# Sample latent attention: values one round later, three output steps in its last round, rotary buffers freed by scores, value weights at another address

**Profiler page.** How to read it: one execution, slowest core, us unless ns; L and a number is a source line. 1 busy time by engine, 2 the same in 40 slices (tenths; PEclk the granted TensorE clock), 3 DMA queues, 4 the chain that set the end, 5 groups by cost and what they waited for, 6 DMA issues and landing times.

```text
span 1498.8 us, 23935 instructions
## 1 busy us (share of the span) xinstructions
PE 1419.3 (95%) x9592; PEld 1263.2 (84%) x9592; DVE 793.8 (53%) x1471; ACT 572.3 (38%) x1021; POOL 112.5 (8%) x211
## 2 busy tenths in 40 slices
PE   6999999999999998879998999999999999999994
PEld 6988899876676665449997798999999989999994
DVE  4474553154655665544787243323444457745677
ACT  3056421126555564442355133313544114403343
POOL 1000000000000402720000200000010001000000
PEclk9999999999999999999999999999999899999997
DMA  6110031230000225735565230123343212114562
GB/s 209 45 39 33 29 100 54 95 117 13 13 1 2 71 76 149 221 125 163 171 202 200 99 113 30 57 53 62 57 63 59 84 50 79 58 41 134 174 204 101
DMA packets 59488, 136.60 MB, mean 91 GB/s; under 512 B 8985, under 2 KB 37882, under 8 KB 58610
## 3 DMA queue, kind: packets, MB, share of 16 engines
q1 hardware_dynamic: 49298, 113.68, 23.5%
q0 software_dynamic: 10080, 21.39, 6.2%
HBM read 121.53 MB, written 13.50 MB: 90 GB/s over the span
## 4 chain that ended last, share of the span: by engine, by line
PE 86%; DVE 6%; issue 3%; ACT 3%; DMA 1%; SPq 1%; POOLq 0%; POOL 0%; ACTq 0%; DVEq 0%
PE ps L543 15%; PE ps L544 15%; PE ps L545 15%; PE ps L597 4%; PE ps L598 4%; PE ps L599 4%; PE ps L930 4%; PE ps L942 2%; PE ps L971 2%; PE ps L1101 2%; PE ps L2792 1%; PE ps L1585 1%; PE ps L2801 1%; PE ps L2796 1%; DMA x_raw<-in_xT 1%
## 5 line engine op out<-in xcount | busy, mean ns | idle before, releaser
L543 PE MATMUL ps<-x_hi,w_hi 128*128 128x352 f32 x1416 | 471.8, 333 | 16.1 <-DVE w_lo L491 11.4
L545 PE MATMUL ps<-x_hi,w_lo 128*128 128x352 f32 x1416 | 457.4, 323 | 0.0
L544 PE MATMUL ps<-x_lo,w_hi 128*128 128x352 f32 x1416 | 457.2, 323 | 0.0
L543 PEld LDWEIGHTS ps<-x_hi,w_hi 128*128 128x128 f32 x1416 | 268.4, 190 | 26.6 <-issue 13.4
L544 PEld LDWEIGHTS ps<-x_lo,w_hi 128*128 128x128 f32 x1416 | 269.3, 190 | 2.3 <-issue 1.2
L545 PEld LDWEIGHTS ps<-x_hi,w_lo 128*128 128x128 f32 x1416 | 268.0, 189 | 0.0
L485 ACT ACTIVATE w_hi<-w_raw 128x1024 fp32r<-128x1024 f32 (+1 forms) x107 | 123.3, 1152 | 299.1 <-PE ps L545 188.8
L491 DVE TENSOR_TENSOR w_lo<-w_raw,w_hi 128x1024 fp32r<-128x1024 f32 (+1 forms) x107 | 143.5, 1342 | 64.5 <-ACT w_hi L485 64.1
L597 PE MATMUL ps<-mx_hi,w_hi 128*128 128x352 f32 x480 | 158.4, 330 | 1.5 <-DVE mx_lo L686 1.2
L598 PE MATMUL ps<-mx_lo,w_hi 128*128 128x352 f32 x480 | 154.8, 323 | 0.0
L599 PE MATMUL ps<-mx_hi,w_lo 128*128 128x352 f32 x480 | 154.8, 322 | 0.0
(11 more groups left out here) (448 smaller groups left out, 1827.9 us busy)
## 6 DMA issues: line engine op xcount, KB each, us to landing
w_raw<-in_w_out SPq DMA_DIRECT2D x48, 640.0 KB, 3.9
w_raw<-in_w_in SPq DMA_DIRECT2D x59, 512.0 KB, 3.7
page<-in_cache_mla SPq DMA_DIRECT2D x128, 128.0 KB, 2.6
kvs<-in_mem_cache SPq DMA_DIRECT2D x16, 512.0 KB, 5.5
x_res<-in_xT SPq DMA_DIRECT2D x24, 176.0 KB, 2.3
x<-x_next POOLq DMA_DIRECT2D x3, 1408.0 KB, 7.2
x_res<-x SPq DMA_DIRECT2D x24, 176.0 KB, 2.4
w_mem<-in_w_mem SPq DMA_DIRECT2D x2, 2048.0 KB, 10.6
```

The lines of the kernel that those rows point to most:

```text
L543: pe.matmul(out, w_hi[:, u % 2, kk], x_hi[:, k, chunk(c)], start=(k == 0), stop=False)
L544: pe.matmul(out, w_hi[:, u % 2, kk], x_lo[:, k, chunk(c)], start=False, stop=False)
L545: mm = pe.matmul(out, w_lo[:, u % 2, kk], x_hi[:, k, chunk(c)], start=False, stop=(k == KX - 1))
```

**Starting point.**

| | before |
|---|---|
| time, median of 3 (lowest to highest) | 1504.31 us (1504.06 to 1507.35) |
| profiled execution: time, span | 1500.38 us, 1498.8 us |
| mean granted TensorE clock | 0.984 of full speed |
| TensorE busy in matmuls | 1419.3 us, 95% of the span |
| VectorE, ScalarE busy | 793.8 us (53%), 572.3 us (38%) |
| chain that ended last, by engine | PE 86%, DVE 6%, issue 3%, ACT 3%, DMA 1%, SyncE's queue 1% |
| DMA | 136.60 MB, mean 91 GB/s |

**Reference program.**

```python
def mla_sample_attend(q_lat, q_rope, latent, k_rope, lat_pool, rope_pool, page_table, e):
    def page_step(carry, pt):
        lat = lat_pool[e, pt]
        kr = rope_pool[e, pt]
        s = _mla_scores(q_lat, q_rope, lat, kr)
        return _softmax_accumulate(carry, s, lat), None
    ...
    carry, _ = lax.scan(page_step, init, page_table.T)
    s_self = _mla_scores(q_lat, q_rope, latent, k_rope)
    s_self = jnp.where(causal, s_self, -jnp.inf)
    m, l, acc = _softmax_accumulate(carry, s_self, latent)
    return (acc / l[..., None]).astype(q_lat.dtype)

# even_sublayer
    o_lat = mla_sample_attend(q_lat, q_rope, latent, k_rope, lat_pool, rope_pool, page_table, e)
    y_a = jnp.einsum('bthc,chv->bthv', o_lat, w_uv).reshape(B, T, W_A)
    ...
    mixed = jnp.concatenate([y_a * jax.nn.silu(g_a), h_b * jax.nn.silu(g_b), y_m * jax.nn.silu(g_m)], axis=-1)
    return mixed @ w_out, latent, k_rope, h_last, new_buf
```

**Modification.** The values of round `e - 1` now run in round `e`, behind that round's transposes and ahead of the next scores (in rounds 4 and 9 ahead of the transposes). The first three output steps run inside round 9, around its transposes and its values. The wait for the last `mx` parts moves from the projection's start to its third block of tokens. GpSimd's rotary transfers wait for scores (`ss_z`) in place of values; the page transfers' wait is as it was. `w_uv` gets another address and is loaded behind the third set of pages, and the rotary queries' copies move into the prompt's attention.

```diff
-        w_uv = place("w_uv", [P, 2, H, 64], S0 + 5120)
-        lat_tm = place("lat_tm", [SM, LAT], at["w_uv"])
+        w_uv = place("w_uv", [P, 2, H, 64], at["vm"] - 2048)
+        lat_tm = place("lat_tm", [SM, LAT], S0 + 9216)
@@ sp_residual
             if l == 0:
-                sp.wait_ge(ya_done, 2)
+                sp.wait_ge(ss_o, 9)
@@ act_out_projection, dve_out_projection
-            for n in range(len(STEPS)):
+            for n in range(3 if l == 0 else 0, len(STEPS)):
@@ pe_out_projection
-            if l == 0:
-                pe.wait_ge(mxs_ready, HI_BEFORE[1])
-            for n in range(len(STEPS)):
+            for n in range(3 if l == 0 else 0, len(STEPS)):
+                if l == 0 and n == KX * LAST:
+                    pe.wait_ge(mxs_ready, HI_BEFORE[1])
                 pe_step(pe, l, n)
@@ dve_between
-            if n == 46:
+            if n == 44:
+                for q in (1, 2, 3):
+                    v.mark(dve.tensor_copy(qsr[32 * q:32 * q + 32, :, :, :], qsr[0:ROPE, :, :, :]))
+                v.settle()
+                dve.tensor_copy(col(1), eps[:, 0:1]).then_inc(l96_in, 1)
+            elif n == 46:
                 dve_qbd(dve, v, 0)
@@ pe_mla_sample
+                    if n == 2:
+                        pe.wait_ge(o_done, len(PARTS))
...
             for e in range(10):
                 if e + 1 < 10:
                     turn(e + 1)
+                if e in (4, 9):
+                    values(e - 1)
+                if e == 9:
+                    pe.wait_ge(mxs_ready, KM)
+                    pe_step(pe, 0, 0)
                 transposes(e)
+                if e and e not in (4, 9):
+                    values(e - 1)
                 if e + 1 < 10:
                     scores(e + 1)
-                values(e)
-                if e in (4, 9):
-                    values_out(e // 5)
+                if e == 5:
+                    values_out(0)
+            pe_step(pe, 0, 1)
+            values(9)
+            pe_step(pe, 0, 2)
+            values_out(1)
@@ act_mla_sample
             for e in range(10):
                 if e + 1 < 10:
                     units(e + 1)
+                if e == 9:
+                    act_hi(act, W_OUT[0] + 1)
                 evacuate(e)
-                act_mx_hi(act, 0, e)
-                if e + 1 < 10:
+                if e < 9:
+                    act_mx_hi(act, 0, e)
                     exps(e + 1)
                 if e == 8:
+                    act_mx_hi(act, 0, 9)
                     act_hi(act, W_OUT[0])
-                if e in (4, 9):
-                    act.wait_ge(olT_z, e // 5 + 1)
+                if e == 9:
+                    act_hi(act, W_OUT[0] + 2)
+                    act_hi(act, W_OUT[0] + 3)
+                if e in (5, 9):
+                    act.wait_ge(olT_z, e // 5 + e // 9)
                     act.activation(flat(olT[:, :, :]), ps[:, 7, P:3 * P], ACT.Copy).then_inc(olT_ev, 1)
@@ dve_mla_sample
+            def finish(g): ...    (reciprocal and scaling of sp_acc, as before)
+            def out_of(g): ...    (product into mx, as before)
             maxima(0)
-            for e in range(10):
-                if e + 1 < 10:
-                    units(e + 1)
+            for e in range(9):
+                units(e + 1)
                 dve_mx_lo(dve, 0, e)
-                if e + 1 < 10:
-                    maxima(e + 1)
-                accumulate(e)
+                if e:
+                    accumulate(e - 1)
+                if e == 5:
+                    finish(0)
+                maxima(e + 1)
+                if e == 5:
+                    out_of(0)
                 if e == 8:
+                    dve_mx_lo(dve, 0, 9)
                     dve_lo(dve, W_OUT[0])
...
+            accumulate(8)
+            dve_lo(dve, W_OUT[0] + 1)
+            dve_step(dve, v, 0, 0)
+            dve_lo(dve, W_OUT[0] + 2)
+            dve_step(dve, v, 0, 1)
+            accumulate(9)
+            finish(1)
+            dve_lo(dve, W_OUT[0] + 3)
+            dve_step(dve, v, 0, 2)
+            out_of(1)
@@ SyncE, page transfers of round r
-                if r == 0:
+                if r == 2:
+                    sp.wait_ge(o_ready, len(PARTS))
+                    sp.wait_ge(gout_done, 64)
                     sp.dma_start(w_uv[:, :, :, :], x["w_uv"]).then_inc(tbl_in, 16)
@@ GpSimd, rotary transfers of round r
                 elif r >= 3:
-                    gp.wait_ge(ss_o, 5 * ((r - 3) // 4) + 2 + (r - 3) % 4)
+                    gp.wait_ge(ss_z, 5 * ((r - 3) // 4) + 2 + (r - 3) % 4)
```

More of the change, by code:

```diff
@@ L251, in build @@
         ropeT = [ropeT0, ropeT1, ropeT2]
-        w_uv = place("w_uv", [P, 2, H, 64], S0 + 5120)
-        lat_tm = place("lat_tm", [SM, LAT], at["w_uv"])
+        w_uv = place("w_uv", [P, 2, H, 64], at["vm"] - 2048)
+        assert at["w_uv"] <= at["kmT"]
+        lat_tm = place("lat_tm", [SM, LAT], S0 + 9216)
         assert at["lat_tm"] <= S0 + 10240
@@ L1778, in accumulate, with finish, out_of @@
                 v.settle()
+            def finish(g):
+                v.then(dve.reciprocal(col(3), col(3)))
+                dve.tensor_scalar(sp_acc[:, :], sp_acc[:, :], col(3), None, ALU.mult).then_inc(ol_ready, 1)
+            def out_of(g):
+                dve.wait_ge(ya_z, g + 1)
+                for r in range(2):
+                    out = mx[64 * r:64 * r + 64, 0:4, T + 16 * g:T + 16 * g + 16]
+                    ins = dve.tensor_tensor(out, out, ps[64 * r:64 * r + 64, 7, 0:64].rearrange(
+                        "p (m c) -> p m c", m=4), ALU.mult)
+                    if r == 0:
+                        v.mark(ins)
+                ins.then_inc(ya_done, 1)
             maxima(0)
-            for e in range(10):
-                if e + 1 < 10:
-                    units(e + 1)
+            for e in range(9):
+                units(e + 1)
                 dve_mx_lo(dve, 0, e)
-                if e + 1 < 10:
-                    maxima(e + 1)
-                accumulate(e)
+                if e:
[5 more added lines that the diff above has]
+                    out_of(0)
                 if e == 8:
+                    dve_mx_lo(dve, 0, 9)
                     dve_lo(dve, W_OUT[0])
[L1790 to L1798, removed]
-                        if r == 0:
-                            v.mark(ins)
-                    ins.then_inc(ya_done, 1)
+            accumulate(8)
[8 more added lines that the diff above has]
+            out_of(1)
         def pe_chunk_turn(pe, n):
```

**After the run.** Change in run time: +0.77%.

The change made the kernel slower. Its median is 1515.08 us (1513.25 to 1518.43) against 1504.18 us (1502.71 to 1507.35) for the kernel before in the same runs: 1.0077 times as long, with a 95% interval of 1.0063 to 1.0092, or 10.9 us by the medians (whose own ratio is 1.0072). The direction was forecast, the size was not: the prediction had 1508.5 us with a range up to 1515.

The account below looks back on a forecast made before the run. The prediction took the chain of waits around the change to run through TensorE. From 1504.3 us, gains of about 11 us and costs of about 16 us summed to 1509 us; it predicted 1508.5 us, from 1499 to 1515.

Parts of the forecast that it names:

- The main cause: Sample rounds: page buffers still freed by values, now about 5 us later, so TensorE stalls for page transfers.
- The size of the page waits: TensorE's page rounds: stalls of 6 us in each of two rounds and some 2 us between groups.
- a stall of 6 us in the fourth and in the last page round: TensorE waiting for pages: about 4 us for the first half and 2 us for the second, in each round.
- one of 2 us in the round between the two groups of sequences: TensorE waiting for pages in the round between groups: some 2 us of cost.
- 2 us more for the first projection with `w_uv`: First output projection: waits 2 us more, since ScalarE copies its operand behind the next exponentials.
- The step that failed: Sample rounds: values put ahead of the scores cover TensorE's 3.6 us wait for VectorE's copies of transposed pages.
- the 7 us that the prediction booked for the sample rounds: TensorE's sample rounds: 3.6 us wait for VectorE's copies covered, 3.3 us rotary wait removed; about 7 us gained.
- The other half: Sample rounds: rotary buffers freed by the scores remove TensorE's single 3.3 us wait for rotary pages.
- The covered wait: Sample rounds: TensorE's 3.6 us wait for VectorE's copies of transposed pages, to be covered by values ahead of scores.
- The last round: End of scores to first output step: 10.6 us before, estimated 6 us after; some 2 us gained in all.
- the first of the moved steps would wait for the splits: First output step still waits for maxima, exponentials and splits of activations and weights; estimated 6 us behind the scores.
- Readying the rotary queries earlier: Rotary queries ahead of the sample rounds: readying them earlier gains 1 to 2 us.

**Why the prediction was right in direction and wrong in size.**

**The main cause was named.** The values of a round free the buffer that a later page transfer fills. Run one round later, they left TensorE too little work between release and need. It waited 12.8 us for pages, against 1.2 us before; from release to the landing of the last page it took 11.1 to 12.2 us, and 11.9 us in the kernel before. With the values alone put back the kernel took 1501.74 us and the page waits were 1.1 us; with a quarter of the page transfers from the fourth page round on, and everything else as changed, it took 1501.91 us and the waits were 1.4 us. The changed kernel took 1515.08 us, the kernel before about 1504 us. Either way of taking the page waits away takes the whole slowdown away.

**The size of the page waits was about right.** The prediction put a stall of 6 us in the fourth and in the last page round and one of 2 us in the round between the two groups of sequences, 14 in all. TensorE waited 5.5, 5.1 and 2.1 us there, and its page waits grew by 11.6 us. The split was less good: in each long stall it put 4 us ahead of the first half of the pages and 2 us ahead of the second. In the fourth round these were 5.3 and 0.3 us, since TensorE transposed the first half in 3.35 us at a granted clock of 0.57, while the second half was still landing. The prediction also had 2 us more for the first projection with `w_uv`; these waits grew from 0.9 to 2.6 us.

**The step that failed is a gain of 3.6 us**, half of the 7 us that the prediction booked for the sample rounds: values put ahead of the scores were to cover TensorE's wait for VectorE's copies of transposed pages. The other half, 3.3 us for the rotary transfers, came: that wait is gone. The covered wait came back at another place. TensorE's waits for copies of transposed pages, by VectorE and ScalarE and ahead of whatever work, were 5.9 us before (3.6 + 1.6 + 0.7) and 5.7 us after (5.0 + 0.7). They moved from the scores to the next transposes. In the old order values stood between the scores and the next transposes, and in that time the maxima and exponentials were taken; in the new order transposes follow the scores at once, and ScalarE copies for them only when its exponentials are done. ScalarE's timeline in the changed kernel (start us, us, what, in brackets its idle time) shows this once, behind scores that ended at 590.75 us:

```profile
592.05 0.29 ACT L1720 ACTIVATE stat<-stat 128x1 f32<-128x1 f32 x1 [3.19 <-DVE stat L1779]
592.25 0.67 ACT L1723 ACTIVATE sp_p<-ps,stat 128x512 f32<-128x512 f32 x1
592.82 0.19 ACT L1723 ACTIVATION_READ_ACCUMULATOR sp_p<-ps,stat 128x1 f32 x1
592.92 1.07 ACT L1714 ACTIVATE latT<-ps 128x512 f32<-128x512 f32 x2
```

TensorE, in the same stretch, stands idle until that copy:

```profile
593.55 1.20 PE L1593 MATMUL ps<-ident,page 128*128 128x128 f32 x9 [1.38 <-ACT latT L1714]
```

With a quarter of the page transfers, and so nearly no page waits, this wait was 8.5 us, and the stage from the prompt's attention to the fourth output step was as long with late values as with early ones (120.3 and 120.6 us, one profile of each). So in these runs the move of the values had nothing to give, with or without pages in time.

**Two smaller gains came out at other sizes.** The last round was booked at 2 us and gave 1: from the end of the last scores to VectorE's sum for the fourth output step it was 32.3 us before (660.74 to 693.06) and 31.3 us after (672.05 to 703.33). The prediction did see that the first of the moved steps would wait for the splits: it waited 4.2 us. Readying the rotary queries earlier was booked at 1 to 2 us and gave more: from the last memory values to the first scores of pages it was 9.5 us before (569.8 to 579.34) and 7.0 us after (571.7 to 578.69).

**The granted clock had no term in the sum.** It is 0.81 behind the first stall, 0.61 behind the second and 0.76 behind the third, each over 6 us. Sixteen transposes of pages took 3.46 us at 626.61 us, behind the second stall, where the granted clock was 0.55, and 2.00 us at 609.98 us, where it was 1.00: the first mostly at the lower of the two levels, 1.2 GHz, the second at 2.4 GHz. The Trainium skill ("TensorE: Matmul & The Clock Gate", section "What's actually happening") says that the array runs at 1.2 GHz when it has been idle and at 2.4 GHz when busy. The trace agrees for the long stall: TensorE was idle for 5.26 us before 606.36 us, and the next 3.3 us ran at 0.57. For half idle stretches it is mixed: 3.20 busy of 6 us stood ahead of the 0.61, while in the kernel before 3.39 busy of 6 us (613 to 619) stood ahead of 1.00. The kernel before lost clock too, at the start of the sample rounds (0.76 from 571 to 577 us) and around the start of its output steps (0.72 and 0.71 from 667 to 679 us). On balance TensorE was busy for 2.3 us longer in the stage for the same 1007 matmuls (105.46 against 103.19 us), at a granted clock of 0.94 against 0.96.

A rough sum for the stage: the prediction's gains of 11 and costs of 16 us make it 5 us longer, and it became 8.3 us longer. The covered wait (3.4 us of 3.6), the last round (1 us) and the clock (2.3 us) made it worse than that; smaller page waits (2.4 us) and the earlier rotary queries (about 1 us) made it better. This is an estimate, since the clock is also in some of the other terms.

**What stays open.** The two profiled spans differ by 14.0 us and not by 10.9, since the profiled execution before was 3.8 us below its median and the changed one 0.7 us below. Of the 14.0 us the stage has 8.3; the work ahead of it was longer by 1.9 us and the work behind it by 3.7 us. Ahead, 1.6 of the 1.9 us arose before the prompt's attention took its first memory values (362.2 us before, 363.8 after), far ahead of the rounds that changed. Behind, all four kernels that hold the change or a part of it were 2.9 to 3.7 us longer than the kernel before, the two without a loss among them. There is one profile of each, the one before was at the upper end of the clocks seen for that kernel (0.976 to 0.984), and no run says whether the change has a part in it.

**What to carry to other kernels.**

Before work that frees a buffer is put later, take two numbers from the trace: the time from release to landing (here 11 to 12 us, of which the issues take 8) and the time between release and need that is left after the move. Where the second is smaller, TensorE waits, as here in three of the five page rounds that reuse a buffer, whatever the move hides. Fewer transfers behind the release took the wait away here; one more buffer, or fewer and larger transfers, might do it with all the pages, but no run tried that. And a wait that moved work covers is only gained if the engine waited for has time left; here it turned up at the next instruction that needed a copy, 5.7 us after for 5.9 us before. The Trainium skill ("DMA: Bandwidth & Descriptors", section "Rules for kernel authors") advises to issue a transfer early and to wait for it late. The runs agree: 12.7 us of transfer cost a wait of 1.1 us when released early, and 11.1 to 12.2 us of it cost 2.1 to 5.5 us in a round when released late.

**What the runs showed of the hardware.**

SyncE's issues of 128 KB pages mostly follow each other at 0.52 us in the changed kernel, so that the last of sixteen goes out over 8 us behind the first (598.60 to 606.83 us); single ones took longer, 1.51 us at 617.14 us:

```profile
616.62 0.33 SPq L2518
617.14 1.51 SPq L2518
618.84 0.33 SPq L2518
```

With four transfers in place of sixteen the wait for pages fell from 12.8 to 1.4 us. Each page was as large as before, but the bytes fell with the issues, so the run does not tell apart which of the two made the wait.
